# Moving four families of split matmul operands to other byte offsets in SBUF

## The diff under test

Start addresses of buffers change, and nothing else: no instruction, shape, order or wait does. ahi_s moves by 192 bytes and alo_s with it, ghi_s and glo_s by 32, mhi and mlo by 64, and plo and phi (phi lies behind pin) by 224. nhi_s and nlo_s, the operands of most 512-column matmuls, stay where they are.

```diff
-        ghi_s, _ = at("ghi_s", [P, KD, SEQ], area1 + 512, F32R)
-        glo_s, _ = at("glo_s", [P, KD, SEQ], 0, F32R)
+        ghi_s, _ = at("ghi_s", [P, KD, SEQ], area1 + 512 + 32, F32R)
+        glo_s, _ = at("glo_s", [P, KD, SEQ], 32, F32R)
...
-        ahi_s, o_s = at("ahi_s", [P, KF, SEQ], 0, F32R)
+        ahi_s, o_s = at("ahi_s", [P, KF, SEQ], 192, F32R)
         alo_s, o_s = at("alo_s", [P, KF, SEQ], o_s, F32R)
...
-        mhi, _ = at("mhi", [P, KD, S], place_of_q, F32R)
-        mlo, _ = at("mlo", [P, KD, S], place_of_u, F32R)
+        mhi, _ = at("mhi", [P, KD, S], place_of_q + 64, F32R)
+        mlo, _ = at("mlo", [P, KD, S], place_of_u + 64, F32R)
...
-        pin, o = at("pin", [P, 2, S], fsl_place)
-        plo, o = at("plo", [P, 2, S], fsl_place, F32R)
+        pin, o = at("pin", [P, 2, S], fsl_place + 224)
+        plo, o = at("plo", [P, 2, S], fsl_place + 224, F32R)
         phi, o = at("phi", [P, 2, S], o, F32R)
```

## The computation

```python
for l in range(2):
    ...
    h = h + jnp.einsum("btd,de->bte", merged, w_out[l])          # l = 1: ghi_s, glo_s
    f = rms_norm(h, ffn_norm_g[l])
    a = jax.nn.silu(f @ w_ffn_gate[l]) * (f @ w_ffn_up[l])
    h = h + a @ w_ffn_down[l]                                    # l = 1: ahi_s, alo_s
...
h = h + 0.5 * swiglu(rms_norm_2(h, ffn1_norm), w_gate, w_up, w_down)   # down: ahi_s, alo_s
h = h + (g_attn * y_attn + g_ssm * y_ssm) @ w_out                # mhi, mlo
h = h + 0.5 * swiglu(rms_norm_2(h, ffn2_norm), w_gate, w_up, w_down)   # down: ahi_s, alo_s
h = h + (p @ ple_w_proj) * sigmoid(rms_norm_2(h, ple_norm) @ ple_w_gate)   # p: phi, plo
```

## The kernel as it stood

| what | value |
|---|---|
| time, median of 3 runs | 3562.84 us (3562.27 to 3564.36) |
| the profiled execution | 3565.33 us, span 3563.4 us, mean granted TensorE clock 0.987 |
| TensorE matmul | busy 3435.1 us, 96% of the span, 19988 matmuls |
| chain that ended last | 75% TensorE, 18% VectorE |
| matmuls on ahi_s, alo_s | 1584 |
| matmuls on ghi_s, glo_s | 192 |
| matmuls on mhi, mlo | 192 |
| matmuls on phi, plo | 48 |

### Profiler output for the unedited kernel

How to read it: one execution, slowest core, us unless ns; L and a number is a source line. 1 busy time by engine, 2 the same in 40 slices (tenths; PEclk the granted TensorE clock), 3 DMA queues, 4 the chain that set the end, 5 groups by cost and what they waited for, 6 DMA issues and landing times.

```text
span 3563.4 us, 49689 instructions
## 1 busy us (share of the span) xinstructions
PE 3435.1 (96%) x19988; PEld 2982.4 (84%) x19988; DVE 2382.9 (67%) x3005; ACT 993.5 (28%) x1716; POOL 2042.8 (57%) x1100
## 2 busy tenths in 40 slices
PE   7999899999999999999999999999999999999997
PEld 7899789999999879977778778878887875788886
DVE  6787898877833578888888863386336765743435
ACT  4406442312110241654232110111114444322201
POOL 4355334655766645533566766677665662466674
PEclk9999999999999999999999999999999999999998
DMA  3122111222323322211223432343335441223332
GB/s 137 60 89 78 48 48 66 83 89 96 126 89 100 111 68 89 81 55 56 83 86 106 147 127 101 100 147 127 100 104 203 142 154 52 91 94 100 101 106 71
DMA packets 96898, 348.29 MB, mean 98 GB/s; under 512 B 10848, under 2 KB 13152, under 8 KB 93664
## 3 DMA queue, kind: packets, MB, share of 16 engines
q1 hardware_dynamic: 80064, 289.44, 24.7%
q10 hardware_dynamic: 16672, 56.70, 4.2%
HBM read 322.32 MB, written 23.79 MB: 97 GB/s over the span
## 4 chain that ended last, share of the span: by engine, by line
PE 75%; DVE 18%; ACT 3%; issue 2%; DMA 1%; POOL 0%; ACTq 0%; DVEq 0%; POOLq 0%
PE acc L521 23%; PE acc L522 22%; PE acc L524 22%; DVE cu L2088 3%; PE acc L783 1%; PE aux L835 1%; DVE ptmp L2291 1%; PE acc L864 1%; PE aux L710 1%; DVE pap L2291 1%; DVE fpr L1821 1%; DVE mtmp L1875 1%; DVE pcp L2291 1%; PE aux L690 1%; PE aux L754 1%
## 5 line engine op out<-in xcount | busy, mean ns | idle before, releaser
L494 POOL TENSOR_SCALAR whi<-raw 128x1024 fp32r<-128x1024 f32 x548 | 624.9, 1140 | 1447.0 <-PE acc L524 1425.9
L496 POOL TENSOR_TENSOR wlo<-raw,whi 128x1024 fp32r<-128x1024 f32 x548 | 1418.0, 2588 | 45.7
L521 PE MATMUL acc<-nhi_s,whi 128*128 128x512 f32 x1568 | 619.8, 395 | 19.6 <-DVE fpr L1818 6.1
L524 PE MATMUL acc<-nhi_s,wlo 128*128 128x512 f32 x1568 | 612.0, 390 | 0.0
L522 PE MATMUL acc<-nlo_s,whi 128*128 128x512 f32 x1568 | 612.0, 390 | 0.0
L521 PE MATMUL acc<-bhi,whi 128*128 128x264 f32 (+1 forms) x1864 | 555.9, 314 | 12.3 <-ACT tqg L1149 5.5
L522 PE MATMUL acc<-blo,whi 128*128 128x264 f32 (+1 forms) x1864 | 542.0, 307 | 0.0
L524 PE MATMUL acc<-bhi,wlo 128*128 128x264 f32 (+1 forms) x1864 | 447.0, 306 | 0.0
L521 PEld LDWEIGHTS acc<-bhi,whi 128*128 128x128 f32 x1864 | 354.1, 190 | 43.4 <-issue 10.5
L521 PEld LDWEIGHTS acc<-nhi_s,whi 128*128 128x128 f32 x1568 | 295.3, 188 | 92.7 <-issue 13.5
L522 PEld LDWEIGHTS acc<-blo,whi 128*128 128x128 f32 x1864 | 353.8, 190 | 14.9
(11 more groups left out here) (410 smaller groups left out, 5865.1 us busy)
## 6 DMA issues: line engine op xcount, KB each, us to landing
raw<-in_w SPq DMA_DIRECT2D x548, 512.0 KB, 3.3
kept_cp<-pcp ACTq DMA_DIRECT2D x4, 1280.0 KB, 6.4
cp<-kept_cp ACTq DMA_DIRECT2D x4, 1280.0 KB, 10.2
kept_ap<-pap ACTq DMA_DIRECT2D x4, 1024.0 KB, 6.1
kept_cs<-pcs ACTq DMA_DIRECT2D x4, 1024.0 KB, 6.4
ap__151<-kept_ap ACTq DMA_DIRECT2D x4, 1024.0 KB, 6.9
cs__162<-kept_cs ACTq DMA_DIRECT2D x4, 1024.0 KB, 6.8
merge_gates<-gout ACTq DMA_DIRECT2D x16, 256.0 KB, 2.2
```

The source lines that it names most:

```text
L494: pool.tensor_scalar(hi, w, 1.0, 0.0, ALU.mult, ALU.add).then_inc(sem("w_hi"), 1)
L496: pool.tensor_tensor(lo, w, hi.bitcast(F32), ALU.subtract).then_inc(sem("w_split"), 1)
L521: pe.matmul(acc[s][:, f, 0:TH], hi, xh[:, f * TH:(f + 1) * TH], start=a, stop=False)
L524: m = pe.matmul(acc[s][:, f, 0:TH], lo, xh[:, f * TH:(f + 1) * TH], start=False, stop=z)
```

## On the chip

Change in run time: +0.37%.

The changed kernel takes 3577.0 us (median of 6 runs, 3573.83 to 3580.44) against 3562.93 us before: a ratio of 1.0037, 95% interval 1.0026 to 1.0048, or about 14 us more. The profiled execution took 3577.15 us, with a span of 3575.2 us against 3563.4 us and the same mean granted clock of 0.987.

The account below looks back on a forecast made before the run. TensorE was taken to bound the kernel where the change acts. 2016 moved matmuls at about 4.3 ns would add 8.7 us, giving 3571.5 us, with a range of 3560 to 3577; slower by over 0.2% had 0.58.

Parts of the forecast that it names:

- the one stage of the old trace: Second layer's merge: same-shape matmuls took 226.7 ns on nhi_s, 232.5 on bhi; read as an offset price, not contention.
- the price of one matmul: Matmuls on moved operands: about 4.3 ns each for lying off the common start, 8.7 us over 2016.
- the 5.8 ns of that stage: Second layer's merge: bhi's extra time per matmul over nhi_s; at that price 2016 moved matmuls would cost 11.7 us.
- these stages pass what a matmul gains or loses on to the end: Down projections: 528 groups of three matmuls run without idle time before them, so interval changes go straight to the end.
- a constant offset would take away the 13.3 ns: Moved matmuls: constant offset separates operand reads from weight loads, saving 26.8 us, to 3536 us; faster by over 0.2%: 0.16.
- only the stride between slices matters and nothing changes: Moved operands: if only the slices' stride matters, the time stays; within 0.2%: 0.26.
- 32 and 224 would behave like the rest: Moved operands at 32 and 224 bytes: no row shows whether they behave alike; they carry only 240 matmuls.

## Looking back

### Why the prediction had the direction, and where its size came short

- **What was forecast.** The matmuls on the moved operands would take longer because they no longer start at the same byte modulo 256 as the weights; 2016 matmuls at 4.3 ns would add 8.7 us, for 3571.5 us. The kernel took 3577.0 us, about 14 us more than before, just at the upper edge of the range of 3560 to 3577: the direction held, and the width of the range covered a price that was too low.
- **The main cause is the distance between activations and weights.** On ahi_s, which carries 1584 of the 2016 matmuls, the interval between starts rose from 226.7 to 233.3 ns when it moved to 192 bytes from the weights. When the weights were moved to the same byte again, together with the buffers below them and with ahi_s left at its new address, the interval fell back to 226.7 ns and the kernel took 3568.3 us, with 3564.5 us for the kernel before beside it. So the addresses count relative to each other. That was forecast from the one stage of the old trace in which an operand on the common start (nhi_s, 226.7 ns) alternates with one whose slices lie at 64, 128, 192 and 0 bytes (bhi, 232.5 ns), and that reading held.
- **The step that was mis-sized is the price of one matmul.** The forecast had the 5.8 ns of that stage and lowered them to 4.3, because slices at 192 bytes looked cheaper than the rest. Measured, 192 costs 6.67 ns: 233.3 ns, like 32, 96, 128 and 224. Over the unbroken tiles of the old trace the slices of bhi at 192 do take a little less, 232.3 ns against 233.3 at 64 and 232.6 at 128, but those at 0 take 230.3 ns: a slice there is not charged as an operand that lies at one distance throughout. With the measured price of each family the sum is 12.5 us, within the 9.3 to 17.1 us of the interval.
- **That the 5.8 ns came close was in part luck.** At the prices of constant distances the four distances of bhi average 3.9 ns over 226.7; the rest of its 5.8 ns comes with their mixture, and no moved operand mixes distances.
- **Where the time sits.** By the intervals 10.6 of the 12.5 us are the three down projections, where TensorE does not idle before these matmuls. With ahi_s and alo_s alone moved, the kernel took 3572.9 us, 8.3 us (5.7 to 12.8) more than before, which fits the forecast that these stages pass what a matmul gains or loses on to the end.
- **The other sides did not come.** One was that a constant offset would take away the 13.3 ns by which 226.7 ns exceeds 512 cycles of 2.4 GHz. Of the eight distances in steps of 32 bytes none was below the 226.7 ns of 0; the next best was 64 with 229.0 ns, on mhi. The other was that only the stride between slices matters and nothing changes: the stride of ahi_s stayed, and its interval rose.
- **That 32 and 224 would behave like the rest** was an open point, and they do: 233.3 ns on ghi_s and on phi.

The SBUF page of the Trainium skill ("SBUF — State Buffer", section "A bandwidth-pool intuition that's wrong") gives TensorE a second, independent read port for loading weights. Taken to mean that the place of the weights cannot matter to the stream, it is not borne out: with the weights and the buffers below them moved and ahi_s left in place, the interval on ahi_s went from 233.3 to 226.7 ns, and the measurement decides.

### What to carry to other kernels

Where weights change with every matmul, as here with fp32r and 512 columns, try to give the activations and both parts of the weights the same start modulo 256 bytes, slice by slice: a slice stride that is a multiple of 256 bytes, and buffers placed alike, kept 226.7 ns, and other distances cost up to 7.7 ns, about 3%. Look for such a price in the old trace first, where two tiles of one shape run beside the same work, and read it from starts over dozens of matmuls. Undo a layout change from its other end, by moving the partner, to see whether an address or a distance counts.

### What the hardware showed that was not expected

- All distances but 0 and 64 cost nearly the same, 233.3 to 234.3 ns at a granted clock of 1.00; 64 costs a third of that (229.0 ns). The traces show no reason for the exception.
- Mixed distances are not the mean of their parts. With the high parts of the weights (whi) alone moved 192 bytes off, and their low parts (wlo) left, a group of three matmuls on ahi_s took as long as with both off, 233.3 ns each; nhi_s, then 0 bytes from whi and 64 from wlo, took 231.1 ns, more than was measured at 0 or at 64 throughout. bhi's 232.2 ns, over slices at 64, 128, 192 and 0, also exceeds the mean of those four, 230.6 ns.
- Nor do the distances modulo 256 settle a mixed case: with whi alone moved, the activations mhi and attn_hi took 231.2 ns, while ahi_s and ghi_s, just as far from whi and wlo, took 233.3 ns. What makes the difference was not tested.
- The duration shown for a matmul grew by 5 ns (389 to 394) where the interval grew by 6.67 ns. This agrees with the Trainium skill ("Perfetto Trace Analysis", section "Tensor Engine Instruction (MATMUL, LD_WEIGHTS)"), by which the end of a matmul in a profile is computed and not observed.
- That the reads of activations and of weights by TensorE get in each other's way would fit, since the interval on ahi_s is the same whether other engines work or not, but it was not shown. Its simplest form, in which each matmul pays for its own distance from the weights that are loaded beneath it, gave 231.1 ns where only the high part of the activations was moved, and 234.4 ns were measured.
